# Head-pair attention with four split buffers, and a short convolution on ScalarE and VectorE, in a fused mixer and mixture-of-experts block

## What was changed

- Attention works on pairs of heads. The score products of the two heads alternate between the upper and the lower 64 rows of TensorE's array, the value products between its two column halves; one product per head adds the key's cumulative gate for both query tiles. Maximum, reciprocal and scaling are one instruction for both heads. The exponentials come one chunk later than the masking.
- The 48 products of the forget logits no longer follow the q chunks in one block; two stand behind every third product of the first three column blocks of each k chunk.
- Four split buffers in place of three. To make room for them, `bias_rest` moves from a place of its own into `cc`, which holds `zT` until the last yc chunk, and it is now loaded and split in two halves.
- The convolution's first tap is a ScalarE copy with a scale, the other two are fused multiply-adds on VectorE.
- In POOL's stream the split of `b_gate_up` stands behind the wait for the last yc chunk, and ahead of the additions into `gate_c`. VectorE waits for `bias_ready` before it copies the second half of `x2T` into `cc`.

```diff
 KEEP_WARM = 6
-NSPLIT = 3
-
-HEAD_0, HEAD_STEP = 34, 2
-TURN_AT, VALUES_AT = 4, 9
-CUMSUM_AT = 18
+NSPLIT = 4
+
+PAIRS = HEADS // 2
+PAIR_0, PAIR_STEP = 34, 4
+EXP_AT, SCALE_AT, TURN_AT, VALUES_AT = 1, 2, 5, 8
+FORGET_GROUP = 1
...
-        s_sb = [at(f"s_sb{t}", "ga", 512 * t, [P, P * (t + 1)]) for t in range(NT)]
-        p_sb = [[at(f"p_sb{i}{t}", "ga", 1536 * (i + 1) + 512 * t, [P, P * (t + 1)]) for t in range(NT)] for i in range(2)]
-        pT_sb = [at(f"pT_sb{i}", "ga", 1536 * (i + 3), [P, 3 * P]) for i in range(2)]
+        TILE = [slice(0, P), slice(P, 3 * P)]
+        p_sb = [at(f"p_sb{i}", "att", 3072 * i, [P, 2, 3 * P]) for i in range(2)]
+        pT_sb = [at(f"pT_sb{i}", "ga", 5 * KB + 1536 * i, [P, 3 * P]) for i in range(2)]
...
-        bias_rest = at("bias_rest", "braw", 0, [3 * E, 2 * FF])
+        bias_rest = at("bias_rest", "cc", 0, [3 * E, FF])
         bias_down = at("bias_down", "gc", 0, [E, D])
...
+            pool.tensor_copy(neg_c[:, TILE[0]], neg_c[:, P:2 * P]).then_inc(neg_c_ready, 1)
             pool.wait_ge(neg_c_ready, 1)
-
-            pool.wait_ge(small_loaded, 16 * 4)
-            pool.wait_ge(h_ready, 2 * NT)
-            for m in range(4):
-                if m % 2 == 0:
-                    pool.wait_ge(bank_read_v, banks_read(group("cx"), m // 2, False))
-                step(pool.tensor_scalar(conv_s[:, m, :], u_pad[:, m, 0:SEQ], taps[:, 0, m:m + 1], None, ALU.mult))
-                for j in (1, 2):
-                    step(pool.tensor_scalar(conv_t[:, m, :], u_pad[:, m, j:j + SEQ], taps[:, j, m:m + 1], None, ALU.mult))
-                    step(pool.tensor_tensor(conv_s[:, m, :], conv_s[:, m, :], conv_t[:, m, :], ALU.add))
-                pool.nop().then_inc(conv_ready, 1)
 
             for b in range(2):
                 m = slice(2 * b, 2 * b + 2)
@@ -545,24 +539,26 @@
                 pool.tensor_tensor(zT[1][:, m, :], conv_s[:, m, :], zT[0][:, m, :].bitcast(F32), ALU.subtract)\
                     .then_inc(zlow_ready, 1)
 
-            for piece in range(3):
-                pool.dma_start(bias_rest[E * piece:E * piece + E, :], b_gate_up).then_inc(bgu_loaded, 16)
-            pool.wait_ge(bgu_loaded, 16 * 3)
-            for q in range(4):
-                cols = slice(512 * q, 512 * q + 512)
-                step(pool.tensor_copy(bias_gu[:, cols], bias_rest[:, cols]))
-                for rows in (2 * E, E):
-                    step(pool.tensor_tensor(bias_rest[0:rows, cols], bias_rest[0:rows, cols], bias_gu[0:rows, cols],
-                                            ALU.subtract))
-                    step(pool.tensor_copy(bias_gu[0:rows, cols], bias_rest[0:rows, cols]))
-            pool.nop().then_inc(bias_ready, 1)
-
-            pool.wait_ge(pv_done, HEADS)
+            pool.wait_ge(pv_done, PAIRS)
             pool.dma_start(g_ffn_b[:, :], g_ffn.rearrange("(a n) -> a n", a=1).broadcast_to([P, D]))\
                 .then_inc(gffn_loaded, 16)
             pool.wait_ge(chunk_used, last_chunk(group("yc", 1)) + 1)
             pool.dma_start(w_rt[:, :, :], w_router.rearrange("(k p) n -> p k n", p=P)).then_inc(wrt_loaded, 16)
             pool.dma_start(g_ffn_col[:, :], g_ffn_cols).then_inc(wrt_loaded, 16)
+
+            for half in range(2):
+                for piece in range(3):
+                    pool.dma_start(bias_rest[E * piece:E * piece + E, :], b_gate_up[:, FF * half:FF * half + FF])\
+                        .then_inc(bgu_loaded, 16)
+                pool.wait_ge(bgu_loaded, 16 * 3 * (half + 1))
+                for q in range(2):
+                    rest, cols = slice(512 * q, 512 * q + 512), slice(FF * half + 512 * q, FF * half + 512 * q + 512)
+                    step(pool.tensor_copy(bias_gu[:, cols], bias_rest[:, rest]))
+                    for rows in (2 * E, E):
+                        step(pool.tensor_tensor(bias_rest[0:rows, rest], bias_rest[0:rows, rest], bias_gu[0:rows, cols],
+                                                ALU.subtract))
+                        step(pool.tensor_copy(bias_gu[0:rows, cols], bias_rest[0:rows, rest]))
+            pool.nop().then_inc(bias_ready, 1)
 
             for half in range(2):
...
                            .then_inc(x2T_by_scalar, 1)
-                if c == last_chunk(0) + NSPLIT:
+                if c == last_chunk(FORGET_GROUP) + NSPLIT:
                     act.wait_ge(forget_abs, 1)
                     act.activation(fa[:, :, :], fa[:, :, :], ACT.Exp, scale=-1.0).then_inc(forget_exp, 1)
                     act.wait_ge(forget_exp1, 1)
                     act.activation(fa[:, :, :], fa[:, :, :], ACT.Ln).then_inc(forget_ln, 1)
-                h, off = divmod(c - HEAD_0 - TURN_AT - NSPLIT, HEAD_STEP)
-                if off == 0 and 0 <= h < HEADS:
+                m = c - last_chunk(group("cx")) - NSPLIT - 1
+                if 0 <= m < 4:
+                    if m % 2 == 0:
+                        act.wait_ge(bank_read_v, banks_read(group("cx"), m // 2, False))
+                    act.activation(conv_s[:, m, :], u_pad[:, m, 0:SEQ], ACT.Copy, scale=taps[:, 0, m:m + 1])\
+                       .then_inc(first_tap, 1)
+                p, off = divmod(c - PAIR_0 - TURN_AT - NSPLIT, PAIR_STEP)
+                if off in (0, 1) and 0 <= p < PAIRS:
+                    h = 2 * p + off
                     act.wait_ge(probs_turned, h + 1)
...
+                    if p >= 1:
+                        act.wait_ge(pv_done, p)
+                    act.copy(pT_sb[off][:, :], ps[6][:, 0:3 * P]).then_inc(probsT_ready, 1)
+                p, off = divmod(c - PAIR_0 - NSPLIT - EXP_AT, PAIR_STEP)
+                if off == 0 and 0 <= p < PAIRS:
+                    act.wait_ge(negmax_ready, NT * p + NT)
+                    for i in range(2):
+                        for t in range(NT):
+                            act.activation(p_sb[p % 2][:, i, TILE[t]], p_sb[p % 2][:, i, TILE[t]], ACT.Exp,
...
+                    for j in (1, 2):
+                        dve.scalar_tensor_tensor(out=conv_s[:, m, :], in0=u_pad[:, m, j:j + SEQ], scalar=taps[:, j, m:m + 1],
+                                                 in1=conv_s[:, m, :], op0=ALU.mult, op1=ALU.add).then_inc(conv_step, 1)
+                        dve.wait_ge(conv_step, 2 * m + j)
+                    dve.engine_nop().then_inc(conv_ready, 1)
+                p, off = divmod(c - PAIR_0 - NSPLIT, PAIR_STEP)
+                if off == 0 and 0 <= p < PAIRS:
+                    if p >= 2:
+                        dve.wait_ge(probs_turned, 2 * (p - 1))
+                    for i in range(2):
+                        dve.wait_ge(scores_ready, 2 * p + i + 1)
+                        for t in range(NT):
+                            w = P * (t + 1)
+                            dve.scalar_tensor_tensor(out=p_sb[p % 2][:, i, TILE[t]], in0=ps[4 + i][:, TILE[t]],
+                                                     scalar=c_q[:, t, 2 * p + i:2 * p + i + 1],
+                                                     in1=causal[:, 2 * P - w:2 * P], op0=ALU.add, op1=ALU.add)\
+                               .then_inc(scores_read, 1)
+                    dve.wait_ge(scores_read, 4 * p + 4)
                     for t in range(NT):
...
+                        dve.tensor_reduce(negmax[:, t, :], p_sb[p % 2][:, :, TILE[t]], AX.X, ALU.max, negate=True)\
                            .then_inc(negmax_ready, 1)
-                h, off = divmod(c - HEAD_0 - NSPLIT - 1, HEAD_STEP)
-                if off == 0 and 0 <= h < HEADS:
+                p, off = divmod(c - PAIR_0 - NSPLIT - SCALE_AT, PAIR_STEP)
+                if off == 0 and 0 <= p < PAIRS:
+                    dve.wait_ge(exp_ready, 4 * p + 4)
+                    step(dve.reciprocal(prec[:, :, :], psum_row[:, :, :]))
                     for t in range(NT):
...
+                        probs = p_sb[p % 2][:, :, TILE[t]]
+                        dve.tensor_tensor(probs, probs, prec[:, t, :].rearrange("p (i a) -> p i a", a=1)
+                                          .broadcast_to([P, 2, P * (t + 1)]), ALU.mult).then_inc(probs_ready, 1)
+                p, off = divmod(c - PAIR_0 - VALUES_AT - NSPLIT - 1, PAIR_STEP)
+                if off == 0 and 0 <= p < PAIRS:
+                    dve.wait_ge(ohigh_ready, p + 1)
+                    dve.tensor_tensor(oT[1][:, p, :], ps[7][:, 0:SEQ], oT[0][:, p, :].bitcast(F32),
...
+                        if g == FORGET_GROUP and m < 3:
+                            forget_part(k, m)
                 ins.then_inc(chunk_used, 1)
-            def scores(h):
-                m, lo = h // 2, HD * (h % 2)
+            def forget_part(k, i):
+
+                part, w = ((0, fl_high), (0, fl_low), (1, fl_high))[i]
                 for t in range(NT):
...
+                    last = pe.matmul(ps[7][:, HEADS * t:HEADS * t + HEADS], hT[part][:, k, P * t:P * t + P], w[:, k, :],
+                                     start=(k == 0 and i == 0 and t == 0), stop=False, skip_group_check=True)
```

(173 more changed lines are left out.)

9 lines of the change are left out of this document (1 added, 8 removed).

## What the kernel has to compute

```python
h = rmsnorm(x, g_mix)
cb, cc, cx, q, k, v, fl, gc, ga = split_cols(h @ w_in)          # w_in 1024 x 5128
u = cc * cx                                                     # short gated convolution, 3 causal taps
conv = sum(conv_w[j] * pad(u)[:, j:j + S] for j in range(3))
y_conv = (cb * conv) @ w_conv_o
c = cumsum(log_sigmoid(fl + b_f))                               # per head
s = q k^T / 8 + (c[query] - c[key]), masked to key <= query
y_attn = (softmax(s) @ v) @ w_attn_o
mixed = sigmoid(gc) * y_conv + sigmoid(ga) * y_attn
x = x + mixed @ w_out
h2 = rmsnorm(x, g_ffn)
logits = h2 @ w_router + b_router; top 4 of 32 experts, softmax gates
gu = h2[rows of e] @ w_gate_up[e] + b_gate_up[e]                # 1024 x 2048 for each expert
act = clamped_swiglu(gu); y = act @ w_down[e] + b_down[e]       # 1024 x 1024 for each expert
out = rmsnorm(x + sum of gate * y, g_final)
```

## Where the time went without the edit

| what | before |
|---|---|
| median of 3 runs | 1159.22 us |
| profiled execution: time, span | 1158.29 us, 1156.5 us |
| mean granted TensorE clock | 0.987 |
| busy: PE, DVE, ACT, POOL | 1082.8, 272.7, 199.3, 69.9 us |
| chain that ended last | PE 62%, DMA 29%, DVE 4%, ACT 2%, issue 1% |
| DMA over the span | 437.25 MB, mean 378 GB/s |

### Profiler output for the unedited kernel

How to read it: one execution, slowest core, us unless ns; L and a number is a source line. 1 busy time by engine, 2 the same in 40 slices (tenths; PEclk the granted TensorE clock), 3 DMA queues, 4 the chain that set the end, 5 groups by cost and what they waited for, 6 DMA issues and landing times.

```text
span 1156.5 us, 13791 instructions
## 1 busy us (share of the span) xinstructions
PE 1082.8 (94%) x5658; PEld 542.3 (47%) x5658; DVE 272.7 (24%) x562; ACT 199.3 (17%) x382; POOL 69.9 (6%) x98
## 2 busy tenths in 40 slices
PE   8999999999999999999898989999999898989896
PEld 7988998633333334333333333333333333333332
DVE  4367657511111112111111121111111111111112
ACT  5354555300000001100000000000000000000002
POOL 2044703000000000000000000000000000000000
PEclk9899999999999999999999979999999999999999
DMA  9972554399999999999999999999999999999994
GB/s 329 386 287 74 174 176 162 146 372 429 428 427 429 427 430 429 428 427 427 431 428 427 428 430 427 427 429 427 427 429 431 427 428 428 430 428 428 428 429 168
DMA packets 43456, 437.25 MB, mean 378 GB/s; under 512 B 5248, under 2 KB 5248, under 8 KB 18752
## 3 DMA queue, kind: packets, MB, share of 16 engines
q1 hardware_dynamic: 42864, 434.71, 90.1%
q0 software_dynamic: 560, 2.10, 0.6%
HBM read 435.75 MB, written 1.05 MB: 378 GB/s over the span
## 4 chain that ended last, share of the span: by engine, by line
PE 62%; DMA 29%; DVE 4%; ACT 2%; issue 1%; POOL 0%; SPq 0%; DVEq 0%; ACTq 0%
DMA ring<-in_w_gate_up 29%; PE ps L1287 24%; PE ps L1305 13%; PE ps L1110 10%; PE ps L1272 4%; PE ps L1259 3%; PE ps L1102 2%; ACT act_T L747 1%; PE ps L1327 1%; PE ps L1205 1%; PE ps L1120 1%; PE ps L1293 1%; DMA g_mix_b<-in_g_mix 1%; DVE act_sb L1004 0%; DVE swi L1001 0%
## 5 line engine op out<-in xcount | busy, mean ns | idle before, releaser
L1287 PE MATMUL ps<-ring,xsT 128*64 128x512 f32 x2048 | 459.7, 597 | 29.6 <-DMA ring<-in_w_gate_up 27.1
L1287 PEld LDWEIGHTS ps<-ring,xsT 128*64 128x64 f32 x2048 | 145.1, 137 | 312.0 <-issue 261.7
L1305 PE MATMUL ps<-ring,act_T 128*64 128x512 f32 x1024 | 226.8, 595 | 22.2 <-ACT act_T L747 22.2
L1305 PEld LDWEIGHTS ps<-ring,act_T 128*64 128x64 f32 x1024 | 71.3, 137 | 155.6 <-issue 134.8
L998 DVE TENSOR_SCALAR glu<-ps 128x512 f32<-128x512 f32 x32 | 22.1, 692 | 453.1 <-PE ps L1287 453.1
L1110 PE MATMUL ps<-hT,w_high 128*128 128x256 f32 x576 | 108.1, 289 | 0.4 <-DVEq L842 0.4
L744 ACT ACTIVATE sig<-glu 128x512 f32<-128x512 f32 x32 | 20.2, 630 | 511.7 <-DVE glu L998 511.7
L797 DVE TENSOR_TENSOR w_low<-ring,w_high 128x512 fp32r<-128x512 f32 x111 | 82.2, 745 | 64.3 <-ACT w_high L619 63.9
L1007 DVE COPY ys<-ps 64x512 f32<-64x512 f32 x32 | 22.2, 694 | 312.0 <-PE ps L1305 312.0
L1110 PEld LDWEIGHTS ps<-hT,w_high 128*128 128x128 f32 x576 | 91.4, 195 | 2.3 <-issue 1.1
L1110 PE MATMUL ps<-hT,w_low 128*128 128x256 f32 x288 | 82.3, 286 | 0.0
(11 more groups left out here) (239 smaller groups left out, 622.9 us busy)
## 6 DMA issues: line engine op xcount, KB each, us to landing
ring<-in_w_gate_up SPq DMA_DIRECT2D x128, 2048.0 KB, 29.8
ring<-in_w_down SPq DMA_DIRECT2D x64, 2048.0 KB, 33.5
ring<-in_w_in SPq DMA_DIRECT2D x20, 1024.0 KB, 14.4
ring<-in_w_out SPq DMA_DIRECT2D x4, 1024.0 KB, 4.8
ring<-in_w_conv_o SPq DMA_DIRECT2D x2, 1024.0 KB, 14.2
ring<-in_w_attn_o SPq DMA_DIRECT2D x2, 1024.0 KB, 9.0
x_res<-in_x SPq DMA_DIRECT2D x2, 512.0 KB, 3.8
out<-h_tok SPq DMA_DIRECT2D x4, 256.0 KB, 2.0
```

The source lines that it names most:

```text
L1287: ins = pe.matmul(bank[lo:lo + 64, :], xsT[parity][:, k, stationary], ring[:, u % NSLOT, 512 * g:512 * g + 512], start=(k == 0), stop=(k = ...
L1305: ins = pe.matmul(ps[7][64 * half:64 * half + 64, :], act_T[:, lo:lo + 64], w[:, 512 * half:512 * half + 512], start=(k == 0), stop=(k == ...
```

## Timing with the edit

New time over old: 1.0042, so close to no change.

The changed kernel takes 1163.00 us (median of 6 runs, 1162.62 to 1164.25), the kernel before 1158.64 us (6 runs, 1156.56 to 1159.89): ratio 1.0042, 95% interval 1.003 to 1.0055. It is slower, by 4.4 us, where 1176 us was forecast.

A forecast was written before the change was run, and what follows sets the result against it. The prediction took TensorE to bound the mixer and the stream of weights (428 GB/s) to bound the experts. With 29 us lost and 11 won, 18 us slower net, it forecast 1176 us, range 1167 to 1184.

The forecast's parts named there:

- Step 1: Mixer ahead of the experts: a microsecond won or lost there moves the end by a microsecond.
- Step 2: POOL's program ahead of the additions into gate_c: the late bias split leaves TensorE idle for about 27 us.
- Step 3: TensorE after its idle time: it comes back at a lower clock for some 2 us.
- Step 4: Mixer gains: clock 5 us, attention's score and value products 6, small stalls 1; 12 us, less about 1.
- The strongest other side: POOL's block is hidden by work taken to depend on it; only gains left, near 1148 us; chance of faster 0.06.

## Review

### Why the prediction had the direction right and the size wrong

**Main cause of the outcome.** The change wins 15 us and loses 20, where 11 and 29 were forecast. The loss is one thing: the split of `b_gate_up` stands in POOL's program between the last use of w_conv_o (yc) and the additions into `gate_c`, on which every product with w_out depends; TensorE stood still for 20.8 us. With that block alone moved to the time right after attention (below: the early split), the changed kernel took 1141.87 us, 1.3% less than the kernel before, in place of 1163.00; with that block alone put late into the kernel before, it took 1180.92 us, 2.0% more. The 15 and 20 us go by the ratios of all runs. The single executions that were profiled give 16.9 and 22.9 us (spans of 1156.5, 1162.5 and 1139.6 us), as the changed kernel's was the slowest of its six and the early split's the fastest of its four.

What failed is the size of two terms of the sum: the stop, put at 27 us and measured at 20.8, and the gains, put at 11 us net and measured at 15. Both errors lie on the same side, and the forecast came out 13 us too high. The direction held because the stop was still larger than the gains, with only 4.4 us to spare.

**Step 1, a microsecond in the mixer is a microsecond at the end: right.** The expert stage streams its weights at 427 to 430 GB/s in nearly all slices, and it keeps its length. Taking the issue of the first `w_down` load after the stream's restart as its start, from there to the end of the span:

| kernel | issue, us | span, us | difference |
|---|---|---|---|
| before | 239.04 | 1156.5 | 917.5 |
| changed | 247.07 | 1162.5 | 915.4 |
| changed, early bias split | 224.29 | 1139.6 | 915.3 |
| changed, early split, no alternation | 224.41 | 1140.5 | 916.1 |
| before, late bias split | 262.87 | 1181.1 | 918.2 |
| before, spread forget products | 235.48 | 1154.1 | 918.6 |
| before, scores grouped | 239.46 | 1157.7 | 918.2 |

The start moves by 38.6 us, the remainder by 3.3.

**Step 2, the stop on POOL: the mechanism right, the term mis-sized.** POOL was expected to hold the additions up by 27 us, with TensorE idle for as long; the stretch from the router's load to the first addition grew by 21.4 us (7.6 to 28.95), and TensorE's wait was 20.8 us. Two items were too large. The loads, by 3.4 us: twice 5.9 us, the time of three pieces of 256 KB, although each half moves only 128 KB a piece; issue to first use took 4.7 and 3.7 us (162.24 to 166.98, 176.98 to 180.70). And the work, by 3.0 us: it was put at 21.5 us, close to the 22.4 that it took beside a busy VectorE. Here the two halves took 9.7 and 8.8 us, since VectorE stood still with the rest for nearly all of it. The same ten steps for a half (casts and subtractions) took 12.5 and 11.8 us where the early split ran beside VectorE. Windows over the second half (length, busy of PE, PEld, DVE, ACT, POOL, then PEclk, DMA, GB/s), first of the changed kernel, then of the one with the early split:
```profile
180.70:189.60 8.90, 0.00 (x0) 0.00 (x0) 0.00 (x0) 0.00 (x0) 8.20 (x10) 0.50 0.00 0
```
```profile
135.40:147.20 11.80, 11.80 (x100) 11.80 (x100) 7.54 (x8) 6.12 (x11) 11.14 (x10) 1.00 0.51 183
```
POOL's ten steps need 8.20 us beside a VectorE at 0.00 and 11.14 us beside one that is busy for 7.54. In these two windows TensorE, ScalarE and the DMA differ as well; single steps tell them apart. The first line below is a subtraction of 64x512 in the kernel before, the second a cast of 64x512 in the changed kernel:
```profile
127.43:128.59 1.16, 1.16 (x12) 1.16 (x11) 0.00 (x0) 1.16 (x3) 1.16 (x1) 1.00 0.39 155
```
```profile
169.38:170.33 0.95, 0.95 (x10) 0.95 (x9) 0.49 (x1) 0.00 (x0) 0.95 (x1) 1.00 0.70 224
```
The subtraction has TensorE and ScalarE at work all the time and VectorE idle, and takes 1.16 us, as in the stop (1.14 to 1.16), where with the early split, beside VectorE, all but one of eight take 1.48 or more. The cast has ScalarE idle and VectorE at work, and takes 0.95 us, where it takes 0.60 in the stop. So it is VectorE that makes the difference, though not beside every step (the subtraction at 168.16 us took 1.16 us beside it). The Trainium skill, page "GPSIMD Engine Reference", section "Key points", says that GpSimd shares its interfaces to SBUF with VectorE and contends with those of VectorE's instructions that have two SBUF inputs; VectorE's split part `w_low` has two, and the rows agree. A stop shortens the work that causes it, because the rival engine stops as well; this the forecast left out.

**Step 3, the lower clock after the stop, put at 2 us: right.** From the first product with w_out to that `w_down` load it took 54.25 us (192.82 to 247.07) at a mean granted clock of 0.91, and 51.81 us with the early split (172.48 to 224.29) at 1.00: 2.4 us.

**Step 4, the gains: right in kind, 12 us forecast less 1, 15 measured.** Up to the last use of w_conv_o the mixer won 13.2 us. The clock, held up by spreading the forget products: 5 us forecast; 4.6 arrived where the k products are read from PSUM (46.85 to 42.22 us), 4.2 where those of cc are (59.88 to 55.73). With the spread products alone and three buffers only 2.5 us were left at the last use of w_conv_o, as the forget gates then fall on the moment at which ScalarE reads the k bank. Attention and the small stalls: 6 + 1 less 1 forecast, 9 arrived (13.2 - 4.2). This is the second term that was too small. From the last product ahead of a head's scores to the first behind them it took 1.53 to 1.65 us before, eight times, 12.4 us in all; for a pair it takes 1.38 to 1.54 us, four times, 5.8 us in all. The scores alone thus give 6.6 us, more than the 6 that were put down for scores and values together. The estimate counted only products that share the array, and left out that grouping saves too: with the grouped order alone, one head at a time, a head's scores took 1.27 instead of 1.56 us, 2.3 us for eight heads. Of the 4.3 us left, most is the shared array: in the changed kernel eight q-k instructions of two heads take 0.86 us where four of one head took 0.85, 3.4 us for four pairs. The small stalls gave nothing up to there, but cost: between 56 and 175 us TensorE waited 0.7 us in the kernel before. In the changed kernel it waited 1.6 us between 56 and 171 us, ahead of the stop, all of it for VectorE's softmax steps. The Trainium skill, page "TensorEngine Tiling (Array Packing)", section "Key Properties", states both rules, that tiles of the array work at the same time and that a change of tiling mode drains the engine; here two score products ran at once, and two changes fewer between 64-row and 96-row products gave 0.29 us. Which of the array's halves a neighbour in the program uses made no difference: with the alternation taken away from the kernel with the early split the ratio stayed at 0.987. Of the difference between 13 and 15 us, 1.3 us lie between the first product with w_out and the expert stage (53.16 us before, 51.81 with the early split), where the kernel before had TensorE wait 1.2 us for a `w_low`; the wait is gone with the early split. Whether the fourth buffer removed it, and what the fourth buffer and the moved convolution are worth, was not tried by itself.

**The strongest other side** was that POOL's block is hidden, at 1148 us. It was not hidden. As a price of the gains alone it was too high: they gave a ratio of 0.9868.

**In sum.** Forecast: 29 lost, 11 won, 18 slower. Measured: 20 lost (1.74%), 15 won (1.3%), 4.4 slower. Both terms missed in the same direction, which is why the time lies outside the range.

### What to carry to other kernels

When a tile is moved to save space, ask what its new place makes it wait for, and what stands behind it in its engine's program: here 4 KB a partition of scratch in a tile that was free too late cost 20 us, and another place, free some 48 us earlier (113 for 161 us), cost nothing. An engine's idle time says nothing of the position of one block in its program. Price a block that will stop the others by its durations beside idle engines, and loads by their new size; and when work is moved off one place, look at what else its engine has to do at the new one.

### What the runs showed of the hardware that was not expected

**Products on different halves of the array start out of program order.** With head after head in the program, two score products still ran at once (they started 0.01 us apart), and the second head's products of 128 columns started ahead of the first head's of 256. The order in which such products are written was worth nothing.

**A stop of TensorE near the end, in some kernels only; its cause is open.** The last combination of the experts' outputs, eight products of 128x512, ran through in 3.67 us in the three kernels with the paired attention, and was broken in the four with attention by heads, by 1.28 (before), 2.13 (late bias split), 2.11 (spread forget products) and 1.69 us (scores grouped), with nothing waited for that the profile shows. Without it, in the changed kernel, and with it, in the kernel before with the scores grouped:
```profile
1152.53 3.67 PE L1293 MATMUL ps<-ys,back 128*128 128x512 f32 x8 [0.89 <-DVE ys L1022]
```
```profile
1141.63 1.89 PE L1306 MATMUL ps<-ring,act_T 128*64 128x512 f32 x8
1144.41 1.10 PE L1273 MATMUL ps<-ys,back 128*128 128x512 f32 x2 [0.89 <-DVE ys L1007]
1147.19 4.54 PE L1273 MATMUL ps<-ys,back 128*128 128x512 f32 x6 [1.69 <-issue]
```
In that kernel and in the one with the forget products spread the products behind the stop also ran at a lower granted clock (0.64 and 0.67; 1.00 in the other five). Stop and clock together make 1.6 to 3.8 us, enough for the 2 to 3 us by which the last column of the table differs between the two families. The code of this part is the same in all of them. In all seven traces a transfer of 16 KB on the queue that loads instructions ends 0.8 to 1.8 us after the start of these eight products; in the four with the stop TensorE goes on 1.2 to 1.4 us after its end. That points to the fetch of code, but no run here shows it.
